# Delta rule's input stage: PSUM banks shared out anew, and the scaling of queries and keys moved ahead of the convolution

## The edit

The eight PSUM banks of the stage are shared out anew: three in place of four for the tiles' products, and two in place of one for the casts. A cast into a bank waits for the scaling that read that bank, which is now the one before last. A tile's product waits for the copy of the tile three before it, in place of four. On VectorE the scaling of an earlier query or key, which stood after the tile's convolution and the other work of the tile, now stands before the convolution. No arithmetic changes.

```diff
--- before.py
+++ after.py
@@ -614,9 +614,9 @@
         wg = sb(nc, ctx, "pd_gates", [P, KD, GATE_COLS])
         wp = sb_parts(nc, ctx, "pd_gates", [P, KD, GATE_COLS])
         ea = sb(nc, ctx, "pd_ea", [P, 1])
-        ps = banks(nc, ctx, "pd_ps", 4)
+        ps = banks(nc, ctx, "pd_ps", 3)
         sums = banks(nc, ctx, "pd_sums", 2)
-        spread = banks(nc, ctx, "pd_spread", 1)[0]
+        spread = banks(nc, ctx, "pd_spread", 2)
         gates = banks(nc, ctx, "pd_gates_ps", 1)[0]
         block = core.open_block(ctx)
         wv = w_view(w, KD)
@@ -654,11 +654,11 @@
                     pe.wait_ge(opened_rest, 1)
                 else:
                     pe.wait_ge(split_ready, c)
-                if t >= 4:
-                    pe.wait_ge(kept, t - 3)
+                if t >= 3:
+                    pe.wait_ge(kept, t - 2)
                 hi, lo = split.parts(c % 2)
                 for k in range(KD):
-                    last = matmul_parts(nc, ps[t % 4][:, :], (hi[:, k, j * P:(j + 1) * P], lo[:, k, j * P:(j + 1) * P]),
+                    last = matmul_parts(nc, ps[t % 3][:, :], (hi[:, k, j * P:(j + 1) * P], lo[:, k, j * P:(j + 1) * P]),
                                         (h_t[0][:, k, :], h_t[1][:, k, :]), k == 0, k == KD - 1)
                 last.then_inc(product, 1)
 
@@ -671,9 +671,9 @@
             def cast_row(n):
                 kind, h = divmod(n, HA)
                 pe.wait_ge(inverted, kind + 1)
-                if n:
-                    pe.wait_ge(scaled, n)
-                nc.tensor.matmul(spread[:, :], core.r[0:HA, R_SEL + h * P:R_SEL + (h + 1) * P], inverse(kind),
+                if n >= 2:
+                    pe.wait_ge(scaled, n - 1)
+                nc.tensor.matmul(spread[n % 2][:, :], core.r[0:HA, R_SEL + h * P:R_SEL + (h + 1) * P], inverse(kind),
                                  start=True, stop=True).then_inc(cast, 1)
 
             def gate_products():
@@ -736,7 +736,7 @@
                 act.wait_ge(product, t + 1)
                 if t >= 2:
                     act.wait_ge(conved, t - 1)
-                nc.scalar.activation(xp[:, t % 2, 3:3 + T], ps[t % 4][:, :], ACT.Copy).then_inc(kept, 1)
+                nc.scalar.activation(xp[:, t % 2, 3:3 + T], ps[t % 3][:, :], ACT.Copy).then_inc(kept, 1)
                 if chunk_at(t) is not None:
                     split_hi(chunk_at(t))
                 if t:
@@ -785,7 +785,7 @@
 
             def scale(n):
                 dve.wait_ge(cast, n + 1)
-                nc.vector.scalar_tensor_tensor(qk[:, n, :], qk[:, n, :], DK ** -0.5 if n < HA else 1.0, spread[:, :],
+                nc.vector.scalar_tensor_tensor(qk[:, n, :], qk[:, n, :], DK ** -0.5 if n < HA else 1.0, spread[n % 2][:, :],
                                                ALU.mult, ALU.mult).then_inc(scaled, 1)
 
             def gate_slopes():
@@ -815,6 +815,8 @@
             nc.vector.memset(xp[:, :, 0:3], 0.0).then_inc(zeroed, 1)
             split_lo(1)
             for t in range(NT):
+                if 0 <= t - CAST_FROM - 1 < NU:
+                    scale(t - CAST_FROM - 1)
                 convolve(t)
                 if chunk_at(t) is not None:
                     split_lo(chunk_at(t))
@@ -832,8 +834,6 @@
                     invert(0)
                 if t == NU + SUM_LAG + 1:
                     invert(1)
-                if 0 <= t - CAST_FROM - 1 < NU:
-                    scale(t - CAST_FROM - 1)
                 if t == 20:
                     dve.wait_ge(turned, 1)
                     nc.vector.tensor_copy(cols[:, :, :, :], gates[:, 0:4 * TT * 8].rearrange("p (a i h) -> p a i h", a=4, i=TT))
```

## What the kernel has to compute

```python
def l2_norm(x):
    xf = x.astype(jnp.float32)
    return xf * lax.rsqrt(jnp.sum(xf * xf, axis=-1, keepdims=True) + EPS)
...
# causal_depthwise_conv: four taps over time, each channel by itself
# h @ w_in gives q, k (8 heads of 128 each), v (8 heads of 256), gate columns and an output branch
# q, k, v <- silu(causal_depthwise_conv(h @ w_in[:, :4096], conv_w))
# q <- l2_norm(q) * 128 ** -0.5,   k <- l2_norm(k)
```

## Baseline

| | |
|---|---|
| median of 3 runs | 3390.41 us (3381.76 to 3399.1) |
| profiled execution | 3385.05 us, span 3383.3 us |
| TensorE matmul busy | 2574.9 us (76%) |
| VectorE busy | 1903.6 us (56%) |
| ScalarE busy | 867.1 us (26%) |
| this stage's tile products | from 34.6 us to about 383 us |

### Its profile

How to read it: one execution, slowest core, us unless ns; L and a number is a source line. 1 busy time by engine, 2 the same in 40 slices (tenths; PEclk the granted TensorE clock), 3 DMA queues, 4 the chain that set the end, 5 groups by cost and what they waited for, 6 DMA issues and landing times. The chain is left out here.

```text
span 3383.3 us, 31668 instructions
## 1 busy us (share of the span) xinstructions
PE 2574.9 (76%) x10713; PEld 1811.6 (54%) x10713; DVE 1903.6 (56%) x3749; ACT 867.1 (26%) x2183; POOL 1324.6 (39%) x977
## 2 busy tenths in 40 slices
PE   6866799798789887979799868897600334999995
PEld 5544688777666676778557664443200234444442
DVE  5532433443231187161136567899988999655555
ACT  3411233321212154131132213333200236311111
POOL 0000232433232212322000225677887885555554
PEclk9877799899889888979885689998855556999998
DMA  3201100022112300212100158999999997899998
GB/s 115 75 25 37 38 13 13 2 87 87 52 62 85 102 1 26 76 57 80 38 4 1 38 190 297 342 371 369 358 333 369 329 320 253 340 404 385 404 400 328
DMA packets 215626, 584.39 MB, mean 173 GB/s; under 512 B 21944, under 2 KB 75608, under 8 KB 215344
## 3 DMA queue, kind: packets, MB, share of 16 engines
q0 software_dynamic: 110592, 402.70, 32.0%
q1 hardware_dynamic: 104880, 179.76, 15.3%
HBM read 580.22 MB, written 2.18 MB: 172 GB/s over the span
## 5 line engine op out<-in xcount | busy, mean ns | idle before, releaser
L2609 POOL DMA_INDIRECT expert_weights<-in_peer_u,expert_ids x384 | 465.8, 1213 | 155.3 <-issue 113.0
L2666 DVE CUSTOM_DVE_ANT_0 expert_weights<-expert_weights,xn 128x1024 f32<-128x1024 f32 x384 | 459.0, 1224 | 66.5 <-DMA expert_weights<-in_peer_u,expert_ids 55.2
L2858 PE MATMUL ex_lone<-expert_weights,ex_diag 128*128 128x512 f32 x512 | 240.6, 624 | 44.1 <-issue 34.8
L2887 PE MATMUL qu_qp<-weights_raw,expert_weights 128*128 128x512 f32 x512 | 244.4, 600 | 8.1 <-DMA weights_raw<-in_peer_v 7.2
L2887 PE MATMUL qu_sp<-weights_raw,expert_weights 128*128 128x512 f32 x512 | 240.6, 592 | 0.0
L2858 PEld LDWEIGHTS ex_lone<-expert_weights,ex_diag 128*128 128x128 f32 x512 | 100.9, 201 | 172.9 <-issue 169.2
L1017 POOL TENSOR_TENSOR dc_em<-dc_dec,early_consts 128x512 f32<-128x512 f32 x8 | 11.2, 1419 | 459.7 <-ACT dc_dec L982 459.7
L2752 ACT ACTIVATE ex_small<-expert_dots 128x1 f32<-128x1 f32 x256 | 51.0, 199 | 530.4 <-DVE expert_dots L2666 460.1
L2609 POOL DMA_INDIRECT expert_weights<-in_peer_v,expert_ids x128 | 143.8, 1124 | 85.8 <-PE ex_lone L2858 38.6
L2887 PEld LDWEIGHTS qu_qp<-weights_raw,expert_weights 128*128 128x128 f32 x512 | 92.7, 189 | 141.6 <-issue 73.2
L2887 PEld LDWEIGHTS qu_sp<-weights_raw,expert_weights 128*128 128x128 f32 x512 | 97.3, 190 | 122.5 <-issue 122.5
(11 more groups left out here) (547 smaller groups left out, 6699.2 us busy)
## 6 DMA issues: line engine op xcount, KB each, us to landing
weights_raw<-in_peer_v SPq DMA_DIRECT2D x128, 512.0 KB
weights_raw<-in_a_w_in SPq DMA_DIRECT2D x24, 1024.0 KB
weights_raw<-in_b_w_in SPq DMA_DIRECT2D x16, 1024.0 KB
weights_raw<-in_peer_query SPq DMA_DIRECT2D x16, 1024.0 KB
weights_raw<-in_w_in SPq DMA_DIRECT2D x14, 1024.0 KB
weights_raw<-in_a_w_out SPq DMA_DIRECT2D x8, 1024.0 KB
weights_raw<-in_b_w_out SPq DMA_DIRECT2D x8, 1024.0 KB
expert_weights<-in_peer_u,expert_ids POOLq DMA_INDIRECT x384
```

The source lines that it names most:

```text
L2609: nc.gpsimd.indirect_dma_start(out=row, out_offset=None, in_=table, in_offset=bass.IndirectOffsetOnAxis(ap=ids[:, tile, s:s + 1], axis=0)) ...
L2666: nc.vector.tensor_tensor_reduce(u, u, xn[:, tile, :], 1.0, 0.0, ALU.mult, ALU.add, dot[:, tile % 2, s:s + 1]).then_inc(dotted, 1)
L2858: last = nc.tensor.matmul(acc[FIRST][half][:, :], diag[:, s % DIAGS, :], v_row(FIRST, s)[:, half * 512:(half + 1) * 512], start=False, sto ...
L2887: last = nc.tensor.matmul(acc[tile][half][:, :], w_t[:, k, b, :], v_block(b)[:, half * 512:(half + 1) * 512], start=False, stop=b == BLOCK ...
```

## Expected

TensorE was taken to bound the stage, idling once per tile; fifteen tiles at 7.0 us plus 3 make 108 us for 233, 125 less; with 3 to 5 us of new waits, 120 off: 3270 us, 3248 to 3296.

## On the chip

Faster: a run takes 3.7% less time than it did.

The changed kernel takes 3268.34 us in the median of 8 runs (3256.86 to 3274.31), the kernel before 3391.71 us (3381.76 to 3404.97, 8 runs). The ratio is 0.9626, with a 95% interval of 0.9603 to 0.9648: faster by 123 us. The profiled execution of the changed kernel has a span of 3263.8 us.

A forecast was written before the change was run, and what follows sets the result against it.

The forecast's parts named there:

- What bounded the stage: TensorE bounds the stage but idles once per tile, the cast waiting for the scaling behind VectorE's convolution: fifteen waits, 78.5 us.
- The clock: TensorE's granted clock falls with the waits: 0.73 between 132 and 365 us, against 1.00 in the 62 us before.
- What removes the wait: With two banks the cast waits for the scaling before last, issued ahead of the previous tile's convolution; the wait vanishes.
- The sum: Fifteen tiles at about 7.0 us, with 3 us for turning the gates, make 108 us.
- turning the gates: Term in the sum over the fifteen tiles: 3 us on top of about 7.0 us a tile.
- The time to be replaced: The stage's 233 us in the kernel before, to become 108 us: 125 us less.
- New waits: Three tile banks in place of four: 3 to 5 us allowed where gates and roots hold up ScalarE's copy.
- The other side: Cast's wait stays, and VectorE waits out sixteen casts of 2 us: about 3423 us; slower by over 0.5% given 0.02.

## Review

### Why the prediction was right

Forecast were 3270 us, within 3248 to 3296, and a gain of 120 us; measured were 3268.34 us and 123 us. The waits vanished as forecast, and they are what the kernel gained by. That the forecast came within 2 us owes something to luck: several terms of its sum were off, and they cancelled. Point by point:

- **What bounded the stage.** The prediction held that TensorE stood still once per tile, because the cast of a row of inverse roots (copying it over all partitions, into a PSUM bank) waited for the scaling of the row before, queued on VectorE behind the convolution of the tile just projected. This was right, and it is the main cause of the measured outcome: those waits were 78.5 us before and none after. What the prediction left out is that the convolution did not stand there alone. In every second tile a split of the weights, 2.29 us, stood behind it, and the wait was, in two neighbouring tiles, 6.46 us with it and 4.26 us without. With nothing but a wait for that convolution and that split put into the changed kernel it took 3373.68 us, 0.9976 of the kernel before, so practically all of the gain hangs on it.
- **The clock.** The prediction held that the granted clock fell with the waits, and its sum took the tiles at the full clock once they were gone. This was right: 0.73 before, 1.00 after over the casts. When throwaway matmuls filled the waits of the kernel before, leaving the wait for the scaling in place, the time fell to 0.9866 of before, and the stage by 42 us. That is a third of the stage's 124 us; the other 82 us are in the main the time the casts spent waiting, listed before at 78.5 us. The Trainium skill, "TensorE: Matmul & The Clock Gate", section "Wait — 56ns, not 53.3ns?", gives 426.7 ns from one matmul of 512 columns to the next at 1.2 GHz and 215.7 ns at 2.4 GHz. The traces here agree at the lower level (0.42 to 0.43 us) and show 0.23 us at the upper one, for a stream in which each matmul loads its own weights; the measurement decides.
- **What removes the wait.** The prediction rested on both measures together, a second bank and an earlier scaling, and did not say which does it. Each does by itself: the earlier scaling alone took 0.9619 of the time before, the second bank with the tiles' fourth bank given up took 0.9621, both together 0.9626, and the intervals cover each other. The reasoning holds for the whole; the halves do not add up, since they are two ways out of one wait.
- **The sum.** Fifteen tiles, from the first cast to the last, were put at 108 us, as 15 times 7.0 and 3 for turning the gates. They take 108.5 us (132.76 to 241.23 us), but by terms that were off and cancelled. The 7.0 us a tile does not follow from what it was said to be made of. With 6.7 us for 24 matmuls of a tile and two of a sum, and 1.0 us for a cast, a tile with a sum comes to 7.7 us, and one without, by an even share of the 26 matmuls, to 7.2; five and ten of these average 7.4. Measured are 7.80 us with a sum and 6.85 us without, 7.2 on average, as a sum is dearer than its two matmuls' share: 6.75 us from copy to copy with one, 5.59 us with neither sum nor cast. A cast was put at 1.0 us and adds 1.26 (6.85 less 5.59). Turning the gates was put at 3 us; the tile with it took 8.75 us against 7.80 us for its neighbours, so 0.95 us.
- **The time to be replaced.** The 108 us from the first cast to the last were set against 233 us, the length of a stretch read from the trace. From cast to cast the kernel before took 229.9 us (132.69 to 362.60), so that part gained 121.4 us and not 125. Another 2.9 us were gained behind the last cast, for which the prediction had no term: to the last copy it is 21.05 us before and 18.15 us after, since before the last cast itself and matmuls behind it were slow (2.04 us for the cast against 1.12). The two differences nearly cancel, which is luck.
- **New waits.** The step that failed: 3 to 5 us were allowed for ScalarE, held up by the gates' functions and the roots, to keep three tile banks occupied. There are none: in the changed kernel's trace no product waits for a tile's copy, and the first cast starts within 0.1 us of where it did. Only one copy found ScalarE still at other work, the one at 92.23 us, right behind the gates' table loads and functions, and it stood just so in the kernel before, at 92.17 us. Without this allowance the forecast would have been 125 us of gain in the stage, where 124.3 us were measured.
- **The other side.** The strongest way to a slower kernel was that the cast's wait stays and VectorE, scaling first, also waits for the cast, for 3423 us. With the earlier scaling and a single bank, where this was most to be feared, only one wait of 0.8 us remained. In program order the cast stands behind the previous tile's product, and the convolution that follows the scaling waits for the next product anyhow.

### What to carry to other kernels

When two engines hand a buffer to and fro, look at what stands ahead of the release in the releasing engine's own queue: here a scaling of 0.68 us kept TensorE waiting 5.2 us on average (78.5 us in 15 waits), since a convolution that needs TensorE's newest result, and in every second tile a split of weights, stood in front of it. Either put work on old data ahead of work on new data, or give a second buffer; check which one the slack needs before spending both, as one of them may be free (the order) while the other takes a bank. And price a wait of TensorE at more than its idle time: here each microsecond of idling listed in the trace cost about 1.6 (124.3 us for 78.5 us), because of the lower clock behind it. This is the price of that series of waits and no constant: with the earlier scaling alone one wait of 0.80 us was left and its tile took 2.3 us longer than in the changed kernel, with the second bank alone one of 0.61 us and 0.6 us.

### What the runs showed of the hardware that was not expected

With the wait put back into the changed kernel, sixteen idle stretches, one per tile (eight of 5.6 us in the mean, seven of 3.3 us and one of 2.7 us), stood beside a mean granted clock of 0.73; one of the shorter, 3.62 us, also had slow matmuls behind it. Far less can have them too. In the kernel with the earlier scaling and a single bank, TensorE was idle for 0.80 us before one cast, and matmuls of that tile then followed each other at 0.42 us in place of 0.23; in the kernel with two banks and the scaling in its old place, 0.61 us at the same point had none. Each was seen in one execution, so what decides between them is not shown. Matmuls whose result nobody reads, put into the idle stretches of the kernel before, went with a granted clock of 0.98 and made the program 1.3% faster, although every cast still came behind the scaling.
